# A decoder block on one core: the attention laid between the last projection groups in steps of two heads, both ends of the kernel rebuilt

### What is the reference?

```python
xn = rms_norm(x, g_mix)                        # (512, 1024)
u, v, q, k, vb = split(xn @ w_in, 5)           # five groups of 512 columns
# mixer A: spatial gate, 4 chunks of 128 tokens, 4 channel groups
u, v = gelu(u), rms_norm(gelu(v), g_v_a)       # v per group of 128 channels
mixed = einsum('gts,nsgd->ntgd', tril(w_s), v) + b_s
y_a = rms_norm(u * mixed, g_out_a)
# mixer B: 8 heads of 64; with 512 tokens and blocks of 256 all past blocks
# are chosen, so this is causal attention
q, k = rms_norm(q, g_q), rms_norm(k, g_k)      # per head
probs = softmax(where(causal, q @ k.T / 8, -1e30))
y_b = rms_norm(probs @ vb, g_out_b)
h = x + concat(y_a, y_b) @ w_out
# top-1 group of 4, then top-2 of its 8 experts: silu(h Wg) * (h Wu) @ Wd
h = h + hier_moe(rms_norm(h, g_ffn))           # 32 experts, hidden 256
h = h + (p @ w_ple) * sigmoid(rms_norm(h, g_ple) @ w_ple_gate)
```

### What was edited?

The order of the projection groups becomes q, k, v of the attention, v_a, u_a. The attention is made in 16 steps, each of one query tile of two heads, whose operands lie in the upper and lower 64 partitions. Steps 0 to 3 each hold a tile of group 3, steps 4 to 11 half a tile of group 4. The mask is added by a product of an identity and the causal matrix, in bf16, into the scores' bank. x is transposed unscaled, its gain goes into the weights and its row scale into the eviction of the projection. The gain of the output norms goes into `w_out`, and their row scales into the update of h. The lower part of `w_out` moves from GpSimd to VectorE. Loads are put in another order, as are the two halves of `w_ple_gate` with what follows them. `lower_weights`, `lower_x` and `lower_out` make the lower parts.

The group order and the loads:

```diff
-        ORDER = [2, 3, 1, 4, 0]
-        OUT_ORDER = [4, 5, 6, 7, 0, 1, 2, 3]
+        ORDER = [2, 3, 4, 1, 0]
+        STEPS = 4 * NT
...
-            for t in range(NT):
-                sp.dma_start(h[:, t], x_v[t]).then_inc(ld_x[t], 16)
-
+            sp.dma_start(h[:, 0], x_v[0]).then_inc(ld_x[0], 16)
             for c in range(4):
                 sp.dma_start(win[:, 0, 2 * c:2 * c + 2], win_v[:, 2 * c:2 * c + 2, ORDER[0] * 512:ORDER[0] * 512 + 512])\
                     .then_inc(ld_win0[c], 16)
+            for t in range(1, NT):
+                sp.dma_start(h[:, t], x_v[t]).then_inc(ld_x[t], 16)
...
+            sp.wait_ge(mix_done, GA)
+            load_gate(3)
+            sp.wait_ge(pv_done, STEPS)
             sp.dma_start(wple, wple_v).then_inc(ld_ple, 16)
             sp.dma_start(p_sb, p_v).then_inc(ld_ple, 16)
             load_down(5)
-            sp.wait_ge(sb_done, 1)
-            load_gate(3)
...
             load_static(4)
+            load_up(3)
+            load_down(3)
...
+            load_wpg(0)
             twos = sp.value_load(regs[0:1, 3 * NPAIR + 1:3 * NPAIR + 2], min_val=NPAIR // 2, max_val=(NR + 1) // 2)
             for b in range(2):
                 sp.wait_ge(st_y[b], 16 * twos)
             for t in range(NT):
                 sp.dma_start(yg[t], y_v[t]).then_inc(ld_yg[t], 16)
+                if t == 0:
+                    load_wpg(1)
```

TensorE:

```diff
+            def transposes_of_x(t):
+                pe.wait_ge(ld_x[t], 16)
+                if t >= 2:
+                    pe.wait_ge(xlo_ready, t - 1)
+                rows = h[:, t].rearrange("p (a k) -> p k a", k=KD)
+                for j in range(KD):
+                    last = nc.tensor.transpose(ps[2 * (t % 2) + j // 4][:, j % 4 * P:j % 4 * P + P], rows[:, j], ident[:, :])
+                last.then_inc(x_turned, 1)
...
-            def project(n, t):
+            def project(n, t, parts=(0, 1)):
                 m = n * NT + t
...
+                for part in parts:
+                    if part == 0:
+                        if n == 0:
+                            pe.wait_ge(xlo_ready, t + 1)
+                        if m >= 2:
+                            pe.wait_ge(proj_ev, m - 1)
+                    for k in range(4 * part, 4 * part + 4):
+                        if t == 0:
+                            pe.wait_ge(whi_ready, KD * n + k + 1)
+                            pe.wait_ge(wlo_ready, KD * n + k + 1)
+                        if n == 0 and t + 1 < NT and k == 5:
+                            transposes_of_x(t + 1)
+                        for a, b in ((x_hi, win_hi), (x_hi, win_lo), (x_lo, win_hi)):
+                            last = mm(ps[4 + m % 2][:, :], a[:, k, t * P:t * P + P], b[:, n % 2, k],
+                                      start=(k == 0 and a is x_hi and b is win_hi), stop=(k == KD - 1 and a is x_lo))
+                    if part == 1:
+                        last.then_inc(proj_done, 1)
...
+            project(2, 0)
+            pe.wait_ge(qk_ready, NT)
             for t in range(NT):
                 for j in range(4):
                     last = nc.tensor.transpose(ps[t][:, j * P:j * P + P], q_b[:, t, j * P:j * P + P], ident[:, :])
                 last.then_inc(qt_done, 1)
...
+            project(2, 1)
+            project(2, 2)
+            pe.wait_ge(qk_ready, 2 * NT)
+            for t in range(NT):
+                pe.wait_ge(qt_ready, t + 1)
+                for j in range(4):
+                    last = nc.tensor.transpose(ps[t][:, j * P:j * P + P], k_b[:, t, j * P:j * P + P], ident[:, :])
+                last.then_inc(kt_done, 1)
+            project(2, 3)
...
+            def scores(s):
+                j, i = s // NT, s % NT
+                for b in range(2):
+                    u = 2 * s + b
+                    if u >= 3:
+                        pe.wait_ge(exp_done, u - 2)
+                for b in range(2):
+                    rows = slice(64 * b, 64 * b + 64)
+                    mm(ps[(2 * s + b) % 3][:, 0:(i + 1) * P], qT[rows, j, i * P:i * P + P], kT[rows, j, 0:(i + 1) * P],
+                       start=True, stop=False)
+                for b in range(2):
+                    mm(ps[(2 * s + b) % 3][:, i * P:i * P + P], ident_b[:, :], causal[:, :],
+                       start=False, stop=True).then_inc(s_done, 1)
+            def turned(s):
+                i = s % NT
+                for b in range(2):
+                    u = 2 * s + b
+                    pe.wait_ge(p_ready, u + 1)
+                    if u >= 2:
+                        pe.wait_ge(pt_ready, u - 1)
+                    for kt in range(i + 1):
+                        last = nc.tensor.transpose(ps[6 + b][:, kt * P:kt * P + P], probs[:, s % 2, b, kt * P:kt * P + P],
+                                                   ident[:, :])
+                    last.then_inc(pt_done, 1)
+            def values(s):
+                j, i = s // NT, s % NT
+                pe.wait_ge(pt_ready, 2 * s + 2)
+                if i == 0 and j:
+                    pe.wait_ge(yblo_ready, j)
+                for kt in range(i + 1):
+                    for b in range(2):
+                        last = mm(ps[3][64 * b:64 * b + 64, i * P:i * P + P],
+                                  v_b[:, kt, (2 * j + b) * DH:(2 * j + b) * DH + DH],
+                                  PT[:, s % 2, b, kt * P:kt * P + P], start=(kt == 0), stop=(kt == i))
+                last.then_inc(pv_done, 1)
...
+                mm(ps[4 + g % 2][:, :], wsT[:, g], v_a[:, :, g * P:g * P + P], start=True, stop=True).then_inc(mix_done, 1)
...
+            pe.wait_ge(kt_ready, NT)
+            scores(0)
+            for s in range(STEPS):
+                if s + 1 < STEPS:
+                    scores(s + 1)
+                if s < 4:
+                    project(3, s)
+                elif s < 12:
+                    project(4, (s - 4) // 2, (s % 2,))
+                elif s < 14:
+                    mixing(2 * (s - 12))
+                    mixing(2 * (s - 12) + 1)
+                turned(s)
+                if s >= 14:
+                    turned_y_a(2 * (s - 14))
+                    turned_y_a(2 * (s - 14) + 1)
+                if s:
+                    values(s - 1)
+            values(STEPS - 1)
```

ScalarE:

```diff
+            def exps(s):
+                for b in range(2):
+                    u = 2 * s + b
+                    act_e.wait_ge(nmx_ready, u + 1)
+                    if u >= 4:
+                        act_e.wait_ge(pt_done, u - 3)
+                    cols = (s % NT + 1) * P
+                    e_.activation(probs[:, s % 2, b, 0:cols], ps[u % 3][:, 0:cols], ACT.Exp, bias=nmx[:, u:u + 1],
...
+            def rows_of_y_b(j):
+                act_e.wait_ge(pv_done, NT * (j + 1))
+                e_.activation(yb_hi[:, j], ps[3][:, :], ACT.Copy).then_inc(ybhi_ready, 1)
+                e_.activation(ysq[:, j], ps[3][:, :], ACT.Square).then_inc(ysq_ready, 1)
...
+            exps(0)
+            for s in range(STEPS):
+                if s + 1 < STEPS:
+                    exps(s + 1)
+                if s in (1, 2):
+                    upper_weights(4, range(4 * (s - 1), 4 * s))
+                if s < 4:
+                    evict(3, s)
+                elif s < 12 and s % 2:
+                    evict(4, (s - 4) // 2)
+                turned_probs(s)
+                if s % NT == 1 and s > 4:
+                    rows_of_y_b(s // NT - 1)
+                if 5 <= s < 9:
+                    upper_out(s - 1)
+                if s >= 14:
+                    upper_out(2 * (s - 14))
+                    rows_of_y_a(2 * (s - 14))
+                    upper_out(2 * (s - 14) + 1)
+                    rows_of_y_a(2 * (s - 14) + 1)
+            rows_of_y_b(3)
...
-            upper_gate(1)
             for t in range(NT):
                 upper_result(t)
+                if t == 0:
+                    upper_gate(1)
```

VectorE:

```diff
+            lower_weights(0)
+            lower_x(1)
+            row_scales(0)
+            lower_x(2)
+            lower_x(3)
+            row_scales(2)
...
+            def row_max(s):
+                for b in range(2):
+                    u = 2 * s + b
+                    dve.wait_ge(s_done, u + 1)
+                    v.tensor_reduce(nmx[:, u:u + 1], ps[u % 3][:, 0:(s % NT + 1) * P], axis=AX.X, op=ALU.max, negate=True)\
+                        .then_inc(nmx_ready, 1)
+            def scale_probs(s):
+                dve.wait_ge(exp_done, 2 * s + 2)
+                link(v.reciprocal(rrec[:, 2 * s:2 * s + 2], rsum[:, 2 * s:2 * s + 2]))
+                for b in range(2):
+                    cols = probs[:, s % 2, b, 0:(s % NT + 1) * P]
+                    v.tensor_scalar(cols, cols, rrec[:, 2 * s + b:2 * s + b + 1], None, ALU.mult).then_inc(p_ready, 1)
...
+            row_max(0)
+            for s in range(STEPS):
+                scale_probs(s)
+                if s + 1 < STEPS:
+                    row_max(s + 1)
+                if s in (2, 3):
```

(148 more changed lines are left out.)

275 lines of the change are left out of this document (90 added, 185 removed).

### Where does the old version spend its time?

One profiled execution on the slowest core, in us unless ns is written; L12 is line 12 of the kernel. 1 busy time (PEld: TensorE's weight loads), 2 busy tenths in 40 slices (PEclk: granted clock), 3 DMA queues, 4 the chain that ended last, 5 costly groups with the idle time before them and its releaser, 6 DMA issues.

```text
span 619.3 us, 10319 instructions
## 1 busy us (share of the span) xinstructions
PE 506.8 (82%) x3852; PEld 339.6 (55%) x3853; DVE 269.5 (44%) x678; ACT 163.5 (26%) x334; POOL 105.8 (17%) x148
## 2 busy tenths in 40 slices
PE   2799999997788899947968899889984558736997
PEld 2688888874565688832424444444442224315885
DVE  5769858118677635643711111211110001148673
ACT  5333233026567501000211111111110001144321
POOL 1002000001373100000033333333331112310000
PEclk9899999999889979968879999999998879987999
DMA  9403303315000230179549999999899999966001
GB/s 337 115 1 137 135 9 128 137 37 235 1 1 1 98 141 34 69 267 423 226 146 411 423 424 423 425 378 420 347 421 424 424 425 425 414 241 270 35 34 69
DMA packets 39656, 141.02 MB, mean 228 GB/s; under 512 B 8880, under 2 KB 9904, under 8 KB 31440
## 3 DMA queue, kind: packets, MB, share of 16 engines
q1 hardware_dynamic: 34688, 132.29, 53.7%
q0 software_dynamic: 4800, 8.41, 3.7%
q10 hardware_dynamic: 144, 0.00, 0.0%
HBM read 136.48 MB, written 11.53 MB: 239 GB/s over the span
## 4 chain that ended last, share of the span: by engine, by line
PE 64%; DVE 15%; DMA 11%; ACT 3%; SPq 3%; issue 3%; POOLq 0%; DVEq 0%; ACTq 0%
PE ps L599 16%; PE ps L807 13%; PE ps L722 8%; PE ps L821 7%; DMA wpg_raw<-in_w_ple_gate 5%; DMA mem<-in_w_up_e 5%; PE ps L664 3%; PE ps L868 2%; PE ps L870 2%; PE ps L869 2%; DVE nmx L1153 2%; SPq L375 2%; PE ps L761 2%; DVE mem L1171 1%; PE ps L752 1%
## 5 line engine op out<-in xcount | busy, mean ns | idle before, releaser
L807 PE MATMUL ps<-mem 128*32 128x256 f32 x1792 | 110.3, 401 | 28.8 <-DMA mem<-in_w_up_e 23.2
L807 PEld LDWEIGHTS ps<-mem 128*32 128x32 f32 x1792 | 64.9, 116 | 83.2 <-issue 33.0
L1353 DVE TENSOR_TENSOR mem<-mem,ps 128x128 f32<-128x128 f32 x28 | 8.1, 288 | 194.0 <-ACT mem L997 194.0
L599 PE MATMUL ps<-hi,hi 128*128 128x512 f32 x160 | 64.3, 402 | 2.9 <-DVE lo L1096 2.9
L821 PE MATMUL ps<-mem 128*32 128x512 f32 x448 | 53.9, 597 | 12.8 <-ACT mem L999 11.9
L599 PE MATMUL ps<-lo,hi 128*128 128x512 f32 x160 | 63.4, 396 | 0.0
L599 PE MATMUL ps<-hi,lo 128*128 128x512 f32 x160 | 63.2, 395 | 0.0
L507 POOL TENSOR_TENSOR lo<-raw,hi 128x1024 fp32r<-128x1024 f32 x8 | 18.8, 2353 | 129.9 <-ACT hi L954 129.9
L997 ACT ACTIVATE mem<-ps 128x128 f32<-128x128 f32 x28 | 7.8, 278 | 120.1 <-PE ps L807 120.1
L599 PEld LDWEIGHTS ps<-hi,hi 128*128 128x128 f32 x160 | 30.8, 193 | 9.5 <-issue 3.2
L599 PEld LDWEIGHTS ps<-hi,lo 128*128 128x128 f32 x160 | 30.7, 192 | 6.7
(11 more groups left out here) (213 smaller groups left out, 819.8 us busy)
## 6 DMA issues: line engine op xcount, KB each, us to landing
mem<-in_w_gate_e SPq DMA_DIRECT2D x13, 2048.0 KB, 19.8
mem<-in_w_up_e SPq DMA_DIRECT2D x13, 2048.0 KB, 25.2
mem<-in_w_down_e SPq DMA_DIRECT2D x26, 1024.0 KB, 22.8
raw<-in_w_in SPq DMA_DIRECT2D x4, 2048.0 KB, 8.0
mem<-in_w_up_e SPq DMA_DIRECT2D x6, 1024.0 KB, 9.0
mem<-in_w_down_e SPq DMA_DIRECT2D x12, 512.0 KB, 10.2
mem<-in_w_gate_e SPq DMA_DIRECT2D x6, 1024.0 KB, 10.0
raw<-in_w_out SPq DMA_DIRECT2D x2, 2048.0 KB, 8.6
```

The lines of the kernel that those rows point to most:

```text
L599: last = mm(ps[4 + m % 2][:, :], a[:, k, t * P:t * P + P], b[:, n % 2, k], start=(k == 0 and a is x_hi and b is win_hi), stop=(k == KD - 1 ...
L807: last = mm(ps[0][64 * c + BLK * s:64 * c + BLK * s + BLK, 0:256], xgT[:, k % 4, at:at + BLK], two[s][:, 0:2, k * FF + c * P:k * FF + c * ...
```

### How fast was the old version?

| | |
|---|---|
| time, median of 3 | 619.19 us |
| the profiled execution: its time, its span | 621.1 us, 619.3 us |
| busy share of the span: TensorE matmul, VectorE, ScalarE, GpSimd | 82%, 44%, 26%, 17% |
| the chain that ended last: TensorE, VectorE, DMA | 64%, 15%, 11% |
| the chain, projections (L599), output product (L722), experts (L807 and L821) | 16%, 8%, 20% |
| slices 20 to 25 of 40 (15.5 us each), GB/s moved | 226, 146, 411, 423, 424, 423 |

### Did it help?

The kernel now needs 2.7% less time.

The changed kernel takes 602.51 us, the median of 4 executions (601.62 to 603.59), against 619.39 us for the kernel before: a ratio of 0.9727, 95% interval 0.9699 to 0.9755. It is 16.9 us faster, where 31 us were forecast, and lies above the forecast range of 577 to 600 us.

A forecast was written before the change was run, and what follows sets the result against it. TensorE, sharing the attention with a chain of short operations, was taken to set the pace until expert weights take over. From 619.2 us, 28 saved before the first output product and 3 at the end gave 588 us, range 577 to 600.

The forecast's parts named there:

- Direction and bound: Whole kernel: TensorE, in attention with a chain of short operations, sets the pace until expert weights do; faster, chance 0.95.
- The start, 8 to 9 us: At the start, x transposed unscaled and weights loaded right behind its first tile end projection group 0 8 to 9 us sooner.
- Steps 0 to 3, 7.5 us each: First four attention steps, with projection work moved in: 7.5 us each.
- Steps 4 to 11, 5.6 us each: Next eight attention steps, with about 2.2 us of attention and projection work on TensorE: 5.6 us each.
- The uncovered tail, 22 us and 4 behind it: Last four attention steps, without projection work: 5.5 us each, then 4 us before the first output product.
- The end, 3 us: Last stage: first product needs only the first half of the gate weights, first tile's rows precede the second half: 3 us saved.
- The way to a slower kernel, 620 to 625 us: Attention chain holds TensorE 3 us more in all 16 steps, 2 MB delay experts 5 us; slower had chance 0.03.

### Why was the prediction right in direction and wrong in size?

The forecast was 588 us, between 577 and 600; the kernel took 602.5. The main cause of the measured outcome, 602.5 us instead of 619.4, is that two projection groups, 44 us of products, now run inside the attention steps and fill TensorE's waits. With these groups made ahead of the steps, and all else as changed, the kernel took 619.57 us (ratio 0.9998, 0.9973 to 1.0024). The main cause of the missed 14 us is one bank of values that ScalarE frees late: with its reading moved ahead in ScalarE's queue, and VectorE's lower part of it ahead in VectorE's, the kernel took 589.25 us.

**Direction and bound: right.** TensorE and the chain of short operations were named as what sets the pace before the experts, and the experts' weights as what keeps its length. From the first output product to the end of the span it was 406.6 us before and 405.9 after, with the transfers busy 95% of 300 to 540 us. The 2 MB of expert weights moved behind the output product showed no cost: the first product of the last stage, the gated embedding, came 351.5 us after the output product, and 355.3 before.

**The start, 8 to 9 us: right to within 2 us.** The first projection group ends at 36.3 us instead of 46.5, 10.2 sooner and somewhat more than forecast, and the attention starts at 84.0 us, as forecast. With all of x loaded ahead of the weights the first projection came 3.6 us later, the output product 3.9 us later, and the kernel took 607.95 us: what the start gives is kept, and the order of the loads is a good third of it. What the transposes of unscaled x give was not run by itself. In the kernel with the projections apart this start is there as well and its time is that of before, since its steps took 84.0 us against 76.6 for the attention before. So there the start's gain was used up by steps that were longer, with 9.6 us of waits for the bank of values in them, and the overlap brought the output product from 212.0 to 195.5 us.

**Steps 0 to 3, 7.5 us each: right.** They took 31.2 us (84.2 to 115.4) for the 30 forecast.

**Steps 4 to 11, 5.6 us each: too short, and this step failed.** They took 50.9 us (115.4 to 166.3) for the 45 forecast. The forecast counted the work of TensorE and VectorE in a step, and not the wait for the one bank that carries the values of every pair of heads. The kernel before has two banks for these values and the changed one has one. At each change of pair ScalarE read this bank behind the copy of a later step's transposes, and VectorE stood idle for that read each time, 8.7 us in all, before it could make its lower part. TensorE stood 3.0 us at 124.7 us, 3.5 us at 149.4 and, in the tail, 2.3 us at 173.5. Behind the first wait the granted clock was 0.60 for 4.3 us, behind the second 0.50 for 4.1, the level of 1.2 GHz; the scores of two heads by 512 columns took 2.08 us there, against 1.13 at full clock. With the reading moved ahead the output product started 14.7 us sooner, at 180.8, and TensorE was busy without a break from 120 to 155 us at a clock of 1.00. The 14.7 us are 8.8 of waits and 5.9 that were lost mostly at half clock. The Trainium skill, page "TensorE: Matmul & The Clock Gate", section "What's actually happening", describes two states, a throttled one at 1.2 GHz that follows idleness and one at 2.4 GHz that activity releases. By that rule, the traces agree: the halves come behind the waits and go with them. Not every wait brings one: with all of x loaded first, a wait of 3.0 us at the same place left the clock full, and the scores behind it took 1.13 us.

The missing term is larger than the 5.9 us of this step's miss. With the reading early steps 4 to 11 took 40.1 us, so the late bank cost 10.8 us there, and 3.8 in the tail. Without it a step takes 5.0 us and not 5.6, about TensorE's own 2.7 us of projection and 2.2 of attention: the forecast had put 4.9 us too much on the eight steps, and that hid a part of the miss. That the kernel with the early reading lies close to the forecast, 589.25 against 588 us, is therefore in part luck.

**The uncovered tail, 22 us and 4 behind it: too short by 3.** It took 29.2 us (166.3 to 195.5), and 25.4 with the reading early, when the wait for the last probabilities was still 6.2 us. So the third wait for the bank is what the forecast missed here. Beside it, TensorE stood 6.0 us for the last scaled probabilities, because VectorE's queue had four lower parts of step 14 in front of them. With the probabilities first, the output product started at 191.6 us instead of 195.5, of which 2.9 us lie where the edit acts, and 3.2 us of the wait came back at the transposes of y_a. The kernel took 599.74 us, a ratio whose interval (0.9623 to 0.9726) overlaps the changed kernel's (0.9699 to 0.9755), so the time supports this less firmly than the trace.

**The end, 3 us: mis-sized, 0.7 measured.** The first gate product came 3.8 us sooner after the output product than before (351.5 us instead of 355.3), by the mechanism forecast. But the second half of the gate weights, now asked for only behind the first tile's rows, landed at 547.0 us, and its 5.4 us of lower parts stood in VectorE's queue ahead of the second tile's rows. TensorE waited 3.0 us. The forecast looked at the first product and not at the second tile. With those rows ahead of the lower parts the wait was gone and the kernel took 600.19 us, ratio 0.969, whose interval (0.9671 to 0.9709) overlaps the changed kernel's (0.9699 to 0.9755). From the first gate product to the end it took 53.2 us there, 54.4 in the changed kernel and 51.2 before: this wait explains 1.2 of the 3.2 us lost, and the cause of the other 2.0 stays open.

In spans the forecast was 588 us and the profile has 601.4: 10.5 us are the time from 84 us to the output product (111.5 instead of 101) and 2.3 the end; 0.6 are rounding and the difference of executions.

**The way to a slower kernel, 620 to 625 us: not seen, and added up wrong.** It put 3 us on each of the 16 steps and 5 us on the experts. That is 53 us on top of 588, or 641 us. Steps 0 to 3 took 1.2 us more than forecast, and the experts were not late.

**A rival that fell: the function changes of ScalarE.** The steps alternate gelu and exponential, 16 table loads of 1283 ns between 88 and 168 us. They look like the cost of the overlap. With gelu replaced by a copy all of them are gone, and the kernel took 601.8 us (ratio 0.9709, 0.9642 to 0.9777), the same within the intervals. ScalarE had room for them while TensorE projected; the output product came at most 2.6 us sooner. The Trainium skill, page "ScalarE: Activation LUTs", section "What ACT_TABLE_LOAD costs", puts 1283 ns on the load and about 1380 ns on a drain beside it. The load agrees to the nanosecond. The drain does not show here: at the change at 123.30 us the load follows 0.02 us after the last read of the accumulator, and the eviction starts at 124.59, when the load ends.

What stays open: the three repairs (the early reading, the last probabilities first, the second tile's rows first) were not run in one kernel, so their sum is not shown.

### What carries over to other kernels?

When independent products are laid into a chain of short operations, price each step by every buffer it must have back, and not only by each engine's work: a single bank at the seam of two groups held TensorE 8.8 us in all, and freeing it early gave 13.3 us. Look in the queue of the engine that frees such a bank at what stands in front of that read; moving the read to the moment its data are complete needed no new buffer. When a change needs more banks than before, ask which buffer lost its second one, as the values did here; a kernel that gives it back was not run. The same question, what now stands ahead of it in the in-order queue, explains a wait of 6.0 us in the tail and one of 3.0 us at the end of this kernel.

### What did the runs show of the hardware that was not expected?

- In the profiled execution of the changed kernel a wait of TensorE of 3.0 us cost 4.7, one of 3.5 cost 6.1 and one of 2.3 cost 3.8. The three waits of 8.8 us together, when removed, brought the output product forward by 14.7 us; the stretches of 4 us behind the first two ran at a granted clock of 0.60 and 0.50.
- The same wait does not always cost the clock. Behind a wait of 3.0 us the scores of two heads by 512 columns took 2.08 us in the changed kernel and 1.13, at full clock, in the one with all of x loaded first; behind the third wait, of 2.3 us, they took 2.08 in the changed kernel and 1.13 in the one without gelu.
- Two heads side by side made the value products shorter by 1.7 times: 16 took 1.09 us, 68 ns each, in steps with four key tiles, where 20 took 2.33 us before, 117 ns each. The Trainium skill, page "TensorEngine Tiling (Array Packing)", section "Theoretical Speedup", has up to 2 times for a dimension of at most 64; the trace is below that bound. With the projections apart it did not show in the time, as those steps took 84.0 us against 76.6 for the attention before, 9.6 us of waits for the one bank of values among them.
- 20.6 us of table loads, 18% of the 111.5 us from the first scores to the output product, lay beside other work and moved the time by less than the intervals can tell.
